# A product-key expert layer: gate spreading off GpSimd in the first pass, second-pass operands fetched in pieces

## What was changed

In the items' loops GpSimd keeps only the gathers. Its subtraction for the row one-hot goes into ScalarE's Square, as scale and per-partition bias, in four operations of 128 elements for one of 512; both engines now prepare turn n in the item after which it is multiplied, not one item earlier. Its multiplication `hit[1]` goes to VectorE. The dots with gathered rows are spread as one per item where the second top-16 has a part and two elsewhere (before: evenly, to item 124). In the second pass the values of a group are fetched block by block (192 KB) as their buffers come free, and the gates in four pieces, two each at two items.

```diff
-DOTS, EARLY, LATE = 7, 15, 124
+DOTS = 7
 def dots_by(s):
-    first = EARLY - DOTS + 1
-    if s <= EARLY:
-        return max(s - DOTS + 1, 0)
-    return min(NDOT, first + ((s - EARLY) * (NDOT - first) + LATE - EARLY - 1) // (LATE - EARLY))
+    return min(NDOT, sum(2 - min(len(parts_of(x)), 1) for x in range(DOTS, s + 1)))
...
+    NPIECE = 4
...
-            def load_a(g):
-                last = g * EB + EB - 1
-                sp.wait_ge(a_out[0], 16 * ((last - 1) // 2 + 1))
-                sp.wait_ge(a_out[1], 16 * (last // 2 + 1))
-                sp.wait_ge(hits_used, NTT)
+            def load_a(g, blocks):
+                for b in blocks:
+                    if g:
+                        sp.wait_ge(w_lo_done, EB * (g - 1) + b + 1)
+                    sp.dma_start(at[:, b, :], S["a_dram"][g * EB + b]).then_inc(at_in[b], 16)
+
+            def load_gates(g, piece):
                 if g:
-                    sp.wait_ge(w_lo_done, EB * g)
-                sp.dma_start(at[:], S["a_dram"][g * EB:(g + 1) * EB].rearrange("b p t -> p b t")).then_inc(at_in, 16)
-
-            def load_gates(g):
-                for x in range(2):
-                    sp.wait_ge(g_out[x], 16 * NTB // 2)
-                sp.wait_ge(ext_folded, 32 * GX)
-                sp.dma_start(gates[:].rearrange("p b j t -> p (b j t)"),
-                             S["gates_dram"][g].rearrange("p b n -> p (b n)")).then_inc(gates_in, 16)
+                    sp.wait_ge(gated, EB * g)
+                t = slice(piece * NTB // NPIECE, (piece + 1) * NTB // NPIECE)
+                sp.dma_start(gates[:, t].rearrange("p b j t -> p (b j t)"),
+                             S["gates_dram"][g][:, t].rearrange("p b n -> p (b n)")).then_inc(gates_in, 16)
...
             for r in range(NK - 2):
                 load(NK + r + 2)
-                if r % QV == QV - 1 and r // QV + 2 < NSB:
-                    load_a(r // QV + 2)
-                    load_gates(r // QV + 2)
-            for n in range(2):
-                sp.wait_ge(a_out[n], 16 * NK // 2)
+                if r and (r - 1) // QV + 2 < NSB:
+                    load_a((r - 1) // QV + 2, PREP[(r - 1) % QV])
+                for at_r, pieces in ((QV - 1, (0, 1)), (QV, (2, 3))):
+                    g = (r - at_r) // QV + 2
+                    if r >= at_r and (r - at_r) % QV == 0 and g < NSB:
+                        for piece in pieces:
+                            load_gates(g, piece)
...
-            def weigh_hits(i):
-                pool.wait_ge(hits_found, i + 1)
-                pool.tensor_tensor(hit[1], hit[1], bc(idx_of(i)[:, 1:HX:2, :], 2, [P, PH, TK, TK]), ALU.mult
-                                   ).then_inc(hits_done, 1)
-
-            def find_far(n):
-                pool.wait_ge(t_copied, Q * n // P + 1)
-                if n >= 2:
-                    pool.wait_ge(g_sum, n - 1)
-                at_n = slice(Q * n, Q * n + Q)
-                pool.tensor_tensor(hot[n % 2], bc(sel[:, 0, at_n], 2, [P, Q, P]), bc(count, 1, [P, Q, P]), ALU.subtract
-                                   ).then_inc(far, 1)
...
             def square(n):
-                act.wait_ge(far, n + 1)
-                act.activation(hot[n % 2], hot[n % 2], ACT.Square).then_inc(far_sq, 1)
+                act.wait_ge(t_copied, Q * n // P + 1)
+                if n >= 2:
+                    act.wait_ge(g_sum, n - 1)
+                for j in range(Q):
+                    t = Q * n + j
+                    act.activation(hot[n % 2][:, j, :], count, ACT.Square, scale=-1.0, bias=sel[:, 0, t:t + 1]
+                                   ).then_inc(far_sq, 1)
...
-                for n in turns_of(s + 1):
+                for n in turns_of(s):
                     square(n)
-                for n in turns_of(s + 1):
+                for n in turns_of(s):
                     one_hot(n)
...
-                    dve.wait_ge(hits_done, i + 1)
+                    step(dve.tensor_tensor(hit[1], hit[1], bc(idx_of(i)[:, 1:HX:2, :], 2, full), ALU.mult))
                     dve.tensor_reduce(res[1], hit[1], AX, ALU.add).then_inc(hits_used, 1)
...
             def gate(g, b):
-                if b == 0:
-                    dve.wait_ge(at_in, 16 * (g + 1))
-                    dve.wait_ge(gates_in, 16 * (g + 1))
+                dve.wait_ge(at_in[b], 16 * (g + 1))
+                dve.wait_ge(gates_in, 16 * NPIECE * (g + 1))
...
             for s in range(NK):
                 split(s + 1)
+                for n in turns_of(s):
+                    weigh_columns(n)
                 for n in range(dots_by(s - 1), dots_by(s)):
                     token_dot(n)
                 for i, part in parts_of(s):
                     second(i, part)
-                for n in turns_of(s + 1):
-                    weigh_columns(n)
```

More of the change, by code:

```diff
@@ L2092, in experts @@
         a_done, a_out = sem("a_done"), [sem(f"a_out{n}") for n in range(2)]
-        at_in, gates_in, gated = sem("at_in"), sem("gates_in"), sem("gated")
+        at_in, gates_in, gated = [sem(f"at_in{b}") for b in range(EB)], sem("gates_in"), sem("gated")
         w_hi_done, w_lo_done = sem("w_hi_done"), sem("w_lo_done")
@@ L2099, in experts @@
         ext_ready, ext_folded = sem("ext_ready"), sem("ext_folded")
-        top_done, e_done, hits_found, hits_done, hits_used, res_part = (
-            sem(n) for n in ("top_done", "e_sel_done", "hits_found", "hits_done", "hits_used", "res_part"))
+        top_done, e_done, hits_used, res_part = (sem(n) for n in ("top_done", "e_sel_done", "hits_used", "res_part"))
         t_done, t_copied = sem("sel_turned"), sem("sel_copied")
-        far, far_sq, rows_done, cols_done, g_sum, g_free = (
-            sem(n) for n in ("far", "far_sq", "rows_done", "cols_done", "g_sum", "g_free"))
+        far_sq, rows_done, cols_done, g_sum, g_free = (
+            sem(n) for n in ("far_sq", "rows_done", "cols_done", "g_sum", "g_free"))
         g_out = [sem(f"g_out{x}") for x in range(2)]
@@ L2178, in _ @@
                 if s == FOLD + 1:
-                    load_a(0)
+                    sp.wait_ge(a_out[0], 16 * EB // 2)
+                    sp.wait_ge(a_out[1], 16 * EB // 2)
+                    sp.wait_ge(hits_used, NTT)
+                    load_a(0, range(EB))
                 if s == item_of(NTURN - 1) + 4:
-                    load_gates(0)
-            store_a(NK - 1)
-            load_a(1)
-            load_gates(1)
+                    for x in range(2):
+                        sp.wait_ge(g_out[x], 16 * NTB // 2)
+                    sp.wait_ge(ext_folded, 32 * GX)
+                    for piece in range(NPIECE):
+                        load_gates(0, piece)
+            store_a(NK - 1)
+            for n in range(2):
+                sp.wait_ge(a_out[n], 16 * NK // 2)
+            load_a(1, range(EB))
+            for piece in range(NPIECE):
+                load_gates(1, piece)
             for r in range(NK - 2):
                 load(NK + r + 2)
-                if r % QV == QV - 1 and r // QV + 2 < NSB:
-                    load_a(r // QV + 2)
-                    load_gates(r // QV + 2)
-            for n in range(2):
-                sp.wait_ge(a_out[n], 16 * NK // 2)
+                if r and (r - 1) // QV + 2 < NSB:
[5 more added lines that the diff above has]
+                            load_gates(g, piece)
         @block.gpsimd
@@ L2223, in _ @@
                                base=0, pattern=[[-1, P]], channel_multiplier=1).then_inc(ident_ready, 1)
-            pool.wait_ge(tops_in, 32)
             for s in range(NK):
-                for i, p in parts_of(s):
-                    if p == 6:
-                        weigh_hits(i)
-                for n in turns_of(s + 1):
-                    find_far(n)
                 if s == DOTS - 1:
@@ L2280, in square @@
             def square(n):
-                act.wait_ge(far, n + 1)
-                act.activation(hot[n % 2], hot[n % 2], ACT.Square).then_inc(far_sq, 1)
+                act.wait_ge(t_copied, Q * n // P + 1)
[5 more added lines that the diff above has]
+                                   ).then_inc(far_sq, 1)
             def one_hot(n):
-                act.wait_ge(far_sq, n + 1)
+                act.wait_ge(far_sq, Q * (n + 1))
                 act.activation(hot[n % 2], hot[n % 2], ACT.Relu, scale=-1.0, bias=1.0).then_inc(rows_done, 1)
@@ L2293, in _ @@
             act.sem_inc(g_free, 2)
+            act.wait_ge(tops_in, 32)
             split(0)
@@ L2442, in second @@
                     dve.tensor_tensor(diff, top, top[:, :, 0:1].broadcast_to([P, PH, TK]), ALU.subtract).then_inc(top_done, 1)
-                    dve.tensor_tensor(hit[1], bc(half_f[1], 3, full),
-                                      number[:].unsqueeze(1).unsqueeze(1).broadcast_to(full), ALU.is_equal
-                                      ).then_inc(hits_found, 1)
+                    step(dve.tensor_tensor(hit[1], bc(half_f[1], 3, full),
```

(1 more changed line is left out.)

## The computation

```python
def peer_ffn(h, w_q, subkeys, exp_u, exp_v):
    ...
    def block(tb):
        q = (tb @ w_q).reshape(PEER_BLOCK, PEER_HEADS, 2, PEER_HALF)
        s = jnp.einsum('thxd,hxnd->thxn', q, subkeys).astype(jnp.float32)
        sv, si = lax.top_k(s, PEER_TOPK)
        cand_s = (sv[:, :, 0, :, None] + sv[:, :, 1, None, :]).reshape(PEER_BLOCK, PEER_HEADS, n_cand)
        cand_i = (si[:, :, 0, :, None] * PEER_N_KEYS + si[:, :, 1, None, :]).reshape(PEER_BLOCK, PEER_HEADS, n_cand)
        top_s, top_j = lax.top_k(cand_s, PEER_TOPK)
        e = jnp.take_along_axis(cand_i, top_j, axis=-1)
        g = jax.nn.softmax(top_s, axis=-1)
        a = jax.nn.gelu(jnp.einsum('thkd,td->thk', exp_u[e], tb).astype(jnp.float32))
        return jnp.einsum('thk,thkd->td', (g * a).astype(tb.dtype), exp_v[e])
```

## The kernel as it stood

| | |
|---|---|
| median of 3 runs | 4358.06 us (4345.77 to 4363.94) |
| the profiled execution's own time | 4367.27 us |
| its span | 4365.6 us |
| TensorE, VectorE busy over the span | 3704.6 us, 2812.7 us |
| 1900 to 3100 us (nearly all of the first pass), stretches of 100 us | TensorE idle 74 us in all, mean granted clock 0.977 |
| 3100 to 4300 us (second pass), the same | TensorE idle 69 us in all, mean granted clock 0.967 |
| 1900 to 2800 us: VectorE busy in each 100 us | 78 to 96 us |
| 1900 to 2800 us: ScalarE busy in each 100 us | 31 to 56 us |
| share of the DMA engines, 2000 to 4300 us | 0.71 to 0.99 |

### Profiler output for the unedited kernel

One profiled execution on the slowest core, in us unless ns is written; L12 is line 12 of the kernel. 1 busy time (PEld: TensorE's weight loads), 2 busy tenths in 40 slices (PEclk: granted clock), 3 DMA queues, 4 the chain that ended last, 5 costly groups with the idle time before them and its releaser, 6 DMA issues. The chain is left out here.

```text
span 4365.6 us, 59198 instructions
## 1 busy us (share of the span) xinstructions
PE 3704.6 (85%) x23055; PEld 3488.8 (80%) x23055; DVE 2812.7 (64%) x4339; ACT 1248.0 (29%) x1440; POOL 1059.2 (24%) x639
## 2 busy tenths in 40 slices
PE   5699997635266989969998998999999999999997
PEld 2488895424255979969898898999999999999996
DVE  1311115266744236668999898877588888888887
ACT  1311113112132132122444554442222222222222
POOL 0000000036100000012354554533233333333331
PEclk9799998777588989989999999999999999999998
DMA  8466620422113222157798898999888888988885
GB/s 352 155 241 240 234 98 16 151 60 42 60 43 146 86 106 73 53 185 268 288 344 287 309 335 297 362 365 369 312 311 334 334 341 313 343 320 333 331 325 219
DMA packets 253664, 1024.10 MB, mean 235 GB/s; under 512 B 26226, under 2 KB 126194, under 8 KB 150722
## 3 DMA queue, kind: packets, MB, share of 16 engines
q1 hardware_dynamic: 183906, 551.92, 34.7%
q0 software_dynamic: 65024, 469.86, 28.9%
q10 hardware_dynamic: 4576, 0.20, 0.1%
HBM read 941.05 MB, written 76.60 MB: 233 GB/s over the span
## 5 line engine op out<-in xcount | busy, mean ns | idle before, releaser
L2203 POOL DMA_INDIRECT exp_row<-in_peer_v,e_idx x192 | 373.0, 1943 | 818.4 <-DVE h_tok L2494 757.3
L2203 POOL DMA_INDIRECT exp_row<-in_peer_u,e_idx x192 | 332.3, 1731 | 537.7 <-DVE tok_a L2483 494.5
L2411 DVE TENSOR_TENSOR part_lo<-raw,part_hi 128x2048 fp32r<-128x2048 f32 x128 | 297.4, 2323 | 242.2 <-ACT part_hi L2254 241.8
L2254 ACT ACTIVATE part_hi<-raw 128x2048 fp32r<-128x2048 f32 x128 | 245.2, 1915 | 675.3 <-DMA raw<-in_vT 222.3
L2373 PE MATMUL ps_v<-h_hi,part_hi 128*128 128x384 f32 x1024 | 356.9, 349 | 57.1 <-DVE part_lo L2411 38.3
L2254 ACT ACTIVATE h_hi<-raw 128x2048 fp32r<-128x2048 f32 x128 | 245.1, 1915 | 537.5 <-PE ps_v L2373 304.4
L2333 PE MATMUL ps_u<-h_hi,part_hi 128*128 128x384 f32 x1024 | 350.4, 342 | 44.5 <-DVE part_lo L2411 44.5
L2333 PE MATMUL ps_u<-h_hi 128*128 128x384 f32 x1024 | 348.3, 340 | 23.4 <-DVE h_lo L2411 23.4
L2373 PE MATMUL ps_v<-h_hi,part_lo 128*128 128x384 f32 x1024 | 354.1, 346 | 11.6 <-issue 11.6
L2373 PE MATMUL ps_v<-h_lo,part_hi 128*128 128x384 f32 x1024 | 354.7, 346 | 0.0
L2411 DVE TENSOR_TENSOR h_lo<-raw,h_hi 128x2048 fp32r<-128x2048 f32 x128 | 294.6, 2302 | 85.1 <-ACT h_hi L2254 74.6
(11 more groups left out here) (413 smaller groups left out, 8462.5 us busy)
## 6 DMA issues: line engine op xcount, KB each, us to landing
raw<-in_uT SPq DMA_DIRECT2D x128, 1024.0 KB
raw<-in_vT SPq DMA_DIRECT2D x128, 1024.0 KB
qkvu<-in_w_ada POOLq DMA_DIRECT2D x64, 1024.0 KB, 7.0
qkvu<-in_w_ada SPq DMA_DIRECT2D x16, 2048.0 KB, 15.6
w_raw<-in_w_in SPq DMA_DIRECT2D x32, 1024.0 KB
wo_raw<-in_w_out_q SPq DMA_DIRECT2D x32, 1024.0 KB, 4.9
a_scratch<-wt SPq DMA_DIRECT2D x128, 192.0 KB, 5.7
gates_scratch<-acc SPq DMA_DIRECT2D x24, 1024.0 KB, 10.2
```

Source lines behind the costliest of these rows:

```text
L2203: pool.indirect_dma_start(rows[n % NG][:], None, table, bass.IndirectOffsetOnAxis(ap=e_idx[:, at_n:at_n + 1], axis=0)).then_inc(row_in[n % ...
L2254: act.activation(hi[n % 2], raw[n % 2][:].rearrange("p (k c) -> p k c", k=KC), ACT.Copy).then_inc(hi_done, 1)
L2411: dve.tensor_tensor(lo[n % 2], raw[n % 2][:].rearrange("p (k c) -> p k c", k=KC), hi[n % 2].bitcast(F32), ALU.subtract).then_inc(lo_done, 1)
```

## Measured

Change in run time: -2.5%.

The changed kernel takes 4252.62 us (median of 4 runs, 4248.99 to 4254.03) against 4361.0 us of the kernel before in the same rounds: ratio 0.9753, 95% interval 0.973 to 0.9776, or 108 us less (98 to 118 us by the interval). The profiled executions spanned 4365.6 us before and 4251.0 us after.

The account below looks back on a forecast made before the run. TensorE was taken to bound both passes of the expert stage, with gaps from late operands and lower clock; 35 us plus 40 us gave 75 us off, 4358 - 75 = 4283, rounded to 4285 us, range 4225 to 4340 us.

Parts of the forecast that it names:

- 35 us expected: First pass: 35 us back of 74 us of TensorE gaps and 28 us of clock loss.
- GpSimd's 96 subtractions: First pass: removing these (153.1 us), which overlap VectorE's 384 column operations (mean 490 ns), should make those operations shorter.
- 102 us of idle time and clock loss: First pass: TensorE's 74 us of gaps and 28 us of clock loss, of which 35 us should come back.
- 40 us expected: Second pass: 40 us back of about 100 us of TensorE waits and clock loss, no bytes saved.
- the burst of 3 MB: Second pass: a group's two 1.5 MB transfers hold up the raw weights; ScalarE waited 222.3 us in 15 waits.
- near full anyway: Second pass: reason for expecting only 40 us back; the DMA engines are near full and another queueing will remain.
- The stretch 3660 to 3670 us: Second pass: TensorE busy 4.37 us at clock 0.86, DMA engines full, offered as a gap where the two transfers go out.
- The 23.6 us of "issue" waits: Second pass: TensorE waits counted with 38.3 us of others and 40 us of clock loss as about 100 us.
- the 100 us: Second pass: 38.3 us and 23.6 us of TensorE's waits with 40 us of clock loss; 40 us expected back.
- The other side: Two gathers per item from item 74 (some 400 GB/s) and pieces delay loads: 4385 us; slower by over 0.5%: chance 0.08.

## Afterwards

### Why the prediction was right, and where its terms were off

- **The direction and the time.** Forecast were 4285 us, 75 us off, in a range of 4225 to 4340 us; measured were 4252.62 us against 4361.0 us, 108 us off. The gain has two main causes that work side by side. In the second pass, 3 MB no longer stand ahead of the raw weights in their queue: with that pass's fetches in pieces alone, the kernel took 4315.77 us, 48 us off. In the first pass, TensorE no longer waits through VectorE and ScalarE for GpSimd's arithmetic: with that moved away alone, the kernel took 4325.36 us, 38 us off. The new spread of the dots alone was worth about 4.5 us (ratio 0.9985, not clear of noise), and 18 us of the first pass (1187.5 to 1169.8 us) once GpSimd was out.
- **The first pass: 35 us expected, 71 us measured.** The sum rested on GpSimd's 96 subtractions, which lengthen VectorE's column operations. That effect is real: their mean went from 490 to 347 ns. But the term was mis-sized: the prediction took 35 us back out of 102 us of idle time and clock loss, without saying why a third, and about 70 us came back (gaps 71.7 to 20.7 us, clock loss some 29 to 10 us). Two things were missing from it. One is the chain: ScalarE waited 304.9 us for the subtractions, and since it works in order, the high parts of the next item waited behind them. From item 48 to item 64 the pass took 174.7 us before and 161.7 us after, 13 us. The other, and the larger, is GpSimd's multiplication of `hit[1]`, which the change moves too and the prediction never names. At its five places (4.55 to 6.51 us each, three with a subtraction queued behind) lay 38 us of TensorE's gaps and about 24 us of the clock loss, 62 us in all, of which 8 us are left. So most of the first pass's gain stands there. No run puts the multiplication back alone, so what it and the queued subtraction cost each is open. With 96 subtractions put back on GpSimd and nobody waiting for them, the first pass took 1203.1 us, 33 us more than without: nothing of it up to item 47, 36 us from there on, and that partly because GpSimd's gathers went out late, which they hardly did in the kernel before.
- **The second pass: 40 us expected, 53 us measured.** That the burst of 3 MB delayed the raw weights was right: at one group's end they came 17 us after they had been asked for, and TensorE's nine gaps behind VectorE's low parts, 38.4 us, fell to one of 5.9 us. With whole transfers again and one raw load issued between the two, the second pass took 1116.3 us, against 1109.2 us with all the pieces and 1161.9 us before: what counts is what stands ahead of the raw load. The rest of the gain is clock: after a gap of 2.90 us the granted clock was 0.79 and 0.87 in two stretches of 10 us, and the loss in the pass went from some 41 us to 20 us. Expected too small was the share that comes back; the DMA engines, "near full anyway", had room: their share from 3150 to 4150 us (two halves) went from 0.87 and 0.88 to 0.91 and 0.90.
- **A row was misread.** The stretch 3660 to 3670 us, with TensorE busy 4.37 us, was offered as the burst's gap. It is the turn of TensorE's loop, above all an "issue" wait of 3.79 us; this turn comes every 16 items and cost 28.6 us before and 26.5 us after. The 23.6 us of "issue" waits, which the prediction counted among what could come back, did not: 23.8 us after. The gaps of the burst were at other group ends. That the second pass came out near its term in spite of this is partly luck: 24 us that did not come back were among the 100 us, of which only 40 were taken.
- **The other side.** Two gathers per item in the late first pass were the strongest way to a slower time. The load did go up, to 421 GB/s at a DMA share of 1.02 from 2900 to 3000 us, against 384 GB/s, and TensorE idled 2.1 us from 2850 to 3060 us where it had idled 0. It cost about 2 us, and not the 27 us by which the forecast for that case (4385 us) lay above 4358 us.
- **Not foreseen: a later start.** The first gelu came at 1912.6 us in place of 1903.7 us. Of these 8.9 us, 7.1 us were there before the stage began, in unchanged code, and why is open. The rest is of the size of a wait that the change adds: ScalarE now waits for the table of counts ahead of its first high part (26.2 us, where it waited 22.8 us for the raw weights). From its last `q_store` operation to the first gelu it took 47.1 to 47.3 us in the five kernels with this wait, and 43.3 to 45.4 us in the three without, so the wait costs 2 to 4 us.

### What to carry to other kernels

Work put on GpSimd because it is idle can cost in three ways: it holds up VectorE's operations, whichever in-order engine waits for its result carries the delay into all that it does next, and what GpSimd issues itself, here the gathers, goes out late. A few large operations can matter more than many small ones: five multiplications stood beside 62 us of lost time, and the group of 96 subtractions drew the eye. Read the longest operation beside the median of a group, and not its mean, to see such hold-ups. Where a large prefetch and a stream that feeds TensorE share a queue, look at how many bytes stand ahead of the next load of the stream: one load between two halves of the burst (ratio 0.9756) did what twelve small pieces did (0.9753). Before an idle stretch is put down to a cause, look at what ended that very gap.

### What the runs showed of the hardware that was not expected

- GpSimd's and VectorE's operations hold each other up: a subtraction of 512 elements went from 1.05 us (median) to as much as 3.09 us, a dot from 2.28 us to 3.12 us. Beside GpSimd's multiplication of 2048 elements (4.56 us) a column operation of 0.34 us took 4.55 us, and beside another (6.51 us) a multiplication of VectorE took 6.50 us in place of 2.29 us.
- A short gap of TensorE cost about as much again in clock: 2.90 us idle, then 0.79 and 0.87 of full clock in two stretches of 10 us. A gap of 1.89 us in the same pass had no low clock with it.
- TensorE loses 3.2 to 8.5 us at each of the six turns of a loop whose body is 16 items (768 matmuls), in every kernel measured here (25.9 to 32.8 us in all), while the DMA engines are near full; whether the one causes the other no run shows.
- The DMA engines moved up to 421 GB/s over 100 us at a share of 1.02, and TensorE was still busy throughout.
